# The convolution's LayerNorm inside a hybrid decoder layer: squares of the next tile ahead of this tile's norms, 1/std and shift in SBUF

## The diff under test

It changes at which place each step of this LayerNorm stands, and where 1/std and the shift lie.

- The squares of tile t + 1 stand behind chunks 11t + 6 and 11t + 7 (four blocks each), ahead of the norms of tile t, which move to 11t + 8 to 11t + 16. So the last two norms of a tile stand behind the next tile's `LN_ST`.
- The root on ScalarE moves one place back (`LN_SQRT`, 11t + 5), behind that place's sigmoid. The silus of a tile move from 11t + 11 to 11t + 17.
- The reciprocal and the shift become `rstd(t)`, for t > 0 behind the last norm of tile t - 1. 1/std goes to LNB and the shift to the SBUF buffer SG, no longer to BM and BQ. The copy to BM is gone. The matmuls of `LN_ST` wait for `D_STB(t-1)` instead of `D_CN(t-1, 7)`.
- The making of the tables for SO starts later and is set closer: `pre_c_ready` from BO 2 and 6 to BO 15 and 19, the eight parts from BO 10, 20, 30, ... to BO 21, 29, 37, GA 4, ..., GA 36. The SP queue's places follow.

```diff
-PRE_C_READY = {("BO", 2): 0, ("BO", 6): 1}
-PRE_C_DVE = {("BO", 10): 0, ("BO", 20): 1, ("BO", 30): 2, ("GA", 0): 3, ("GA", 10): 4, ("GA", 20): 5, ("GA", 30): 6, ("GA", 38): 7}
-PRE_C_PE = {("BO", 16): 0, ("BO", 26): 1, ("BO", 36): 2, ("GA", 6): 3, ("GA", 16): 4, ("GA", 26): 5, ("GA", 36): 6, ("SO", 2): 7}
-
-LN_SQ = {11 * t + i: (t, (2 * i, 2 * i + 1)) for t in range(NTI) for i in range(4)}
+PRE_C_READY = {("BO", 15): 0, ("BO", 19): 1}
+PRE_C_DVE = {("BO", 21): 0, ("BO", 29): 1, ("BO", 37): 2, ("GA", 4): 3, ("GA", 12): 4, ("GA", 20): 5, ("GA", 28): 6, ("GA", 36): 7}
+PRE_C_PE = {("BO", 26): 0, ("BO", 34): 1, ("GA", 1): 2, ("GA", 9): 3, ("GA", 17): 4, ("GA", 25): 5, ("GA", 33): 6, ("SO", 1): 7}
+
+LN_SQ = {i: (0, (2 * i, 2 * i + 1)) for i in range(4)}
+LN_SQ |= {11 * t + 6 + i: (t + 1, range(4 * i, 4 * i + 4)) for t in range(4) for i in range(2)}
 LN_ST = {11 * t + 4: t for t in range(NTI)}
-LN_NORM = {11 * t + n: (t, cs) for t in range(NTI)
-           for n, cs in ((5, (0,)), (6, (1,)), (7, (2, 3)), (8, (4,)), (9, (5, 6)), (10, (7,)))}
-LN_SILU = {11 * t + 11: (t, range(8)) for t in range(4)}
-LN_SILU |= {n: (LAST, cs) for n, (t, cs) in LN_NORM.items() if t == LAST}
+LN_SQRT = {11 * t + 5: t for t in range(NTI)}
+LN_RQ = {5: 0} | {11 * t + 5: t for t in range(1, NTI)}
+LN_NORM = {11 * t + n: (t, cs) for t in range(4) for n, cs in ((8, (0, 1)), (9, (2,)), (10, (3, 4)), (11, (5,)), (15, (6,)), (16, (7,)))}
+LN_NORM |= {50: (LAST, (0, 1)), 51: (LAST, (2, 3)), 52: (LAST, (4, 5)), 53: (LAST, (6,)), 54: (LAST, (7,))}
+LN_SILU = {11 * t + 17: (t, range(8)) for t in range(4)}
+LN_SILU |= {n + 1: (LAST, cs) for n, (t, cs) in LN_NORM.items() if t == LAST}
...
-            if k == 3:
+            if k == 16:
                 SP.wait_ge(*D_BBP.at(0))
...
-            if k == 13:
+            if k == 15:
                 load("s2", ("kw", 0), kwsc[0], *(AT["kw", e] for e in range(4)))
...
         load("s1", ("cs", 1), cssc[1], P_GA.at(0, 39), AT["cs", 2], AT["cs", 3])
-        cs_store(7)
...
             if t > 0:
-                PE.wait_ge(*D_CN.at(t - 1, 7))
+                PE.wait_ge(*D_STB.at(t - 1))
...
+            if n in LN_SQRT:
+                t = LN_SQRT[n]
+                nt = NT_OF[t]
                 ACT.wait_ge(*D_STA.at(t))
-                act(LNB[:, 0:nt], LNB[:, 0:nt], AF.Sqrt).then_inc(*A_STB.inc(t))
+                act(LNA[:, 0:nt], LNA[:, 0:nt], AF.Sqrt).then_inc(*A_STB.inc(t))
...
-                DVE.scalar_tensor_tensor(out=LNB[:, 0:nt], in0=PS[:, BQ, 0:nt], scalar=EPS, in1=LNA[:, 0:nt],
+                DVE.scalar_tensor_tensor(out=LNA[:, 0:nt], in0=PS[:, BQ, 0:nt], scalar=EPS, in1=LNA[:, 0:nt],
                                          op0=ALU.add, op1=ALU.subtract).then_inc(*D_STA.inc(t))
-                DVE.wait_ge(*A_STB.at(t))
-                dv(DVE.reciprocal(out=LNA[:, 0:nt], in_=LNB[:, 0:nt]))
-                dv(DVE.scalar_tensor_tensor(out=PS[:, BQ, 0:nt], in0=PS[:, BM, 0:nt], scalar=-1.0, in1=LNA[:, 0:nt],
-                                            op0=ALU.mult, op1=ALU.mult))
-                DVE.tensor_copy(out=PS[:, BM, 0:nt], in_=LNA[:, 0:nt]).then_inc(*D_STB.inc(t))
-                DVE.wait_ge(*D_STB.at(t))
+            if n in LN_RQ and LN_RQ[n] == 0:
+                rstd(0)
...
-                    dv(TTm(out=nrm(t, c), in0=tokens(CVN, t)[:, c, :], in1=PS[:, BM, 0:nt], op=ALU.mult))
-                    TTm(out=nrm(t, c), in0=nrm(t, c), in1=PS[:, BQ, 0:nt], op=ALU.add).then_inc(*D_CN.inc(t, c))
+                    dv(TTm(out=nrm(t, c), in0=tokens(CVN, t)[:, c, :], in1=LNB[:, 0:NT_OF[t]], op=ALU.mult))
+                    TTm(out=nrm(t, c), in0=nrm(t, c), in1=shift_row(t), op=ALU.add).then_inc(*D_CN.inc(t, c))
+            if n in LN_RQ and LN_RQ[n] > 0:
+                DVE.wait_ge(*D_CN.at(LN_RQ[n] - 1, 7))
+                rstd(LN_RQ[n])
+
+        def rstd(t):
+
+            nt = NT_OF[t]
+            DVE.wait_ge(*A_STB.at(t))
+            dv(DVE.reciprocal(out=LNB[:, 0:nt], in_=LNA[:, 0:nt]))
+            DVE.scalar_tensor_tensor(out=shift_row(t), in0=PS[:, BM, 0:nt], scalar=-1.0, in1=LNB[:, 0:nt],
+                                     op0=ALU.mult, op1=ALU.mult).then_inc(*D_STB.inc(t))
+            DVE.wait_ge(*D_STB.at(t))
+
+        def shift_row(t):
+            return view(SG, 0, [(1, 2 * NTMAX)]).bitcast(F32)[:, 0:NT_OF[t]]
```

More of the change, by code:

```diff
@@ L1997, in conv_ln @@
                 DVE.wait_ge(*A_STA.at(t))
-                DVE.scalar_tensor_tensor(out=LNB[:, 0:nt], in0=PS[:, BQ, 0:nt], scalar=EPS, in1=LNA[:, 0:nt],
+                DVE.scalar_tensor_tensor(out=LNA[:, 0:nt], in0=PS[:, BQ, 0:nt], scalar=EPS, in1=LNA[:, 0:nt],
                                          op0=ALU.add, op1=ALU.subtract).then_inc(*D_STA.inc(t))
-                DVE.wait_ge(*A_STB.at(t))
-                dv(DVE.reciprocal(out=LNA[:, 0:nt], in_=LNB[:, 0:nt]))
-                dv(DVE.scalar_tensor_tensor(out=PS[:, BQ, 0:nt], in0=PS[:, BM, 0:nt], scalar=-1.0, in1=LNA[:, 0:nt],
-                                            op0=ALU.mult, op1=ALU.mult))
-                DVE.tensor_copy(out=PS[:, BM, 0:nt], in_=LNA[:, 0:nt]).then_inc(*D_STB.inc(t))
-                DVE.wait_ge(*D_STB.at(t))
+            if n in LN_RQ and LN_RQ[n] == 0:
+                rstd(0)
             if n in LN_NORM:
                 t, cs = LN_NORM[n]
-                nt = NT_OF[t]
                 for c in cs:
```

## What the kernel has to compute

```python
glu = cg[..., :CONV_WIDTH] * jax.nn.sigmoid(cg[..., CONV_WIDTH:])
cv = causal_depthwise_conv(hist, p['conv_w'], p['conv_b'])           # width 31, 1024 channels
cv = jax.nn.silu(layer_norm(cv, p['conv_ln_g'], p['conv_ln_b']))     # the LN of this case
pb = cv @ p['w_b_out'] + p['b_b_out']
mix = (gate_a * pa + gate_b * pb) @ p['w_o'] + p['b_o']
```

## Where the time went without the edit

| | us |
|---|---|
| median of three runs | 1561.65 (1559.22 to 1564.43) |
| profiled execution, whole time | 1559.86 |
| its slowest core, first to last instruction | 1558.8 |
| its cores | 1543.3 to 1558.8 |

### Profiler output for the unedited kernel

How to read it: one execution, slowest core, us unless ns; L and a number is a source line. 1 busy time by engine, 2 the same in 40 slices (tenths; PEclk the granted TensorE clock), 3 DMA queues, 4 the chain that set the end, 5 groups by cost and what they waited for, 6 DMA issues and landing times.

```text
span 1558.8 us, 29974 instructions; the slowest of 8 cores (1543.3 to 1558.8 us)
## 1 busy us (share of the span) xinstructions
PE 1278.2 (82%) x11060; PEld 697.6 (45%) x11094; DVE 897.5 (58%) x1667; ACT 479.4 (31%) x845; POOL 362.9 (23%) x583
## 2 busy tenths in 40 slices
PE   2667888866548986599669999888999999999994
PEld 1335644544334443255444554445445545544442
DVE  5677377756336768774304698877332342345776
ACT  2336433322223682245534200223103303302221
POOL 5323207786787800000000000000000000001343
PEclk8879999989778998799879999999999999999997
DMA  8734541497992321264674235002303203203112
GB/s 173 172 90 125 165 145 60 123 308 196 311 252 80 72 40 36 62 172 136 202 190 94 37 130 146 1 28 55 55 1 59 51 1 57 53 0 68 68 68 82
DMA packets 67195, 162.14 MB, mean 104 GB/s; under 512 B 15199, under 2 KB 40991, under 8 KB 58701
## 3 DMA queue, kind: packets, MB, share of 16 engines
q1 hardware_dynamic: 59277, 109.67, 22.6%
q0 software_dynamic: 5040, 36.93, 13.6%
q10 hardware_dynamic: 2736, 13.63, 2.6%
HBM read 159.86 MB, written 38.72 MB: 127 GB/s over the span
## 4 chain that ended last, share of the span: by engine, by line
PE 55%; DVE 19%; issue 9%; DMA 8%; POOL 5%; ACT 3%; DVEq 1%; SPq 0%; POOLq 0%; ACTq 0%
PE PS L1200 20%; PE PS L1218 16%; PE PS L1209 7%; PE PS L1398 4%; DMA WSL<-winsc 3%; PE PS L1232 2%; DMA W<-wall 1%; DVE LN L2017 1%; POOL XH L1026 1%; POOL XH L1025 1%; DMA nim_s<-OST 1%; DVE R L2182 1%; POOL SCR L1023 1%; POOL SCR L1024 1%; DVE XH L1686 1%
## 5 line engine op out<-in xcount | busy, mean ns | idle before, releaser
L1218 PE MATMUL PS<-WSL,H 128*128 128x512 bf16 x1062 | 240.4, 381 | 11.7 <-DVE H L2140 10.6
L1017 POOL DMA_DIRECT2D WSL<-wall x26 | 14.7, 565 | 815.3 <-PE PS L1218 312.5
L1456 ACT ACTIVATE H<-PS,VECS 128x432 bf16<-128x432 f32 (+1 forms) x160 | 98.3, 622 | 311.7 <-PE PS L1200 311.7
L1209 PE MATMUL PS<-XB,WSL 128*128 128x440 bf16 (+1 forms) x800 | 158.0, 354 | 14.5 <-DMA W<-wall 9.9
L1218 PEld LDWEIGHTS PS<-WSL,H 128*128 128x128 bf16 x1088 | 106.4, 98 | 140.1 <-issue 13.9
L2214 DVE TENSOR_TENSOR R<-PS,R 128x512 f32<-128x512 f32 x136 | 94.0, 691 | 126.2 <-PE PS L1218 124.9
L2140 DVE TENSOR_TENSOR H<-H 128x432 bf16<-128x432 bf16 (+1 forms) x160 | 68.7, 439 | 127.4 <-ACT H L1456 126.8
L1200 PE MATMUL PS<-X,WSL 128*128 128x432 bf16 (+1 forms) x640 | 122.7, 353 | 5.6 <-DVE X L2196 5.6
L1200 PE MATMUL PS<-X,WS 128*128 128x432 bf16 (+1 forms) x640 | 119.6, 347 | 0.0
L1209 PEld LDWEIGHTS PS<-XB,WSL 128*128 128x128 bf16 x800 | 77.2, 98 | 88.5 <-issue 20.4
L1209 PE MATMUL PS<-XB,W 128*128 128x440 bf16 (+1 forms) x480 | 106.0, 376 | 9.1 <-DVE GL L1921 9.1
(11 more groups left out here) (218 smaller groups left out, 2046.0 us busy)
## 6 DMA issues: line engine op xcount, KB each, us to landing
WSL<-wall POOLq DMA_DIRECT2D x26, 1024.0 KB, 9.7
WSL<-winsc ACTq DMA_DIRECT2D x11, 1024.0 KB, 8.9
X<-gsc SPq DMA_DIRECT2D x32, 303.0 KB, 6.7
WA<-winsc SPq DMA_DIRECT2D x8, 1024.0 KB, 6.0
XS<-xp SPq DMA_DIRECT2D x15, 512.0 KB, 10.3
R<-xp SPq DMA_DIRECT2D x15, 512.0 KB, 5.5
yp<-R SPq DMA_DIRECT2D x15, 512.0 KB, 2.6
X<-gsc SPq DMA_DIRECT2D x32, 220.0 KB, 7.8
```

The source lines that it names most:

```text
L1209: ins = MM(shifts(b, t), lhsT=wm[:, kc, o4 * 128:(o4 + 1) * 128], rhs=x[:, kc], start=(kc == 0), stop=(kc == 7))
L1218: ins = MM(PS[:, b, :], lhsT=cols(act, 128 * r, 128)[:, kc, :], rhs=wm[:, kc, :], start=(kc == 0 and bias is None), stop=(kc == 7))
L1456: return ACT.activation(out=out, in_=in_, func=func, bias=bias, scale=scale)
```

## On the chip

New time over old: 0.9892, so faster.

The changed kernel takes 0.9892 of the time before, with a 95% interval from 0.9875 to 0.991. Of the median of 1562.88 us that the kernel before had beside it (four runs) that is 1546.0, a gain of 16.9 us; the forecast was 1544 and its range 1535 to 1554. The profiled execution took 1545.94, with cores from 1529.5 to 1544.9. (In some executions the cores of one die ran at a lower clock whatever the kernel; those are left out of every comparison here, and since two of the changed kernel's four were such, its raw median is 1581.61 and its ratio rests on the other two, 1545.94 and 1544.44.)

A forecast was written before the change was run, and what follows sets the result against it. TensorE was taken to set most of the time, VectorE its holes. SO starting 13.9 us earlier plus 4 in SO gave 17.9, taken as 17.5: 1559.9 - 17.5 = 1542.4 profiled, 1544 median, range 1535 to 1554.

The forecast's parts named there:

- Lap 1: GB, statistics of tile 0 to tile 1: no wait for squares, 19.5 us, a gain of 4.8.
- Lap 2: GB, statistics of tile 1 to tile 2: 6.7 us wait at chunk 24, ending at 556.5 instead of 554.6.
- the term of the norms: GB, tile 0's norms under POOL's scan: 0.38 us lost each, 2.0 us a block.
- Lap 3: GB, statistics of tile 2 to tile 3: 2.6 us wait at chunk 35, 23.8 us, ending at 580.3 instead of 578.3.
- The last statistics: BO, statistics of tile 4: the wait of 10.65 us for the last tile's squares is gone.
- BO: Waits of 8.4 us at chunk 12, 4.2 at chunk 16, about 2 at the first table; end 666.7, gain 15.9.
- GA: Stage between BO and SO: five tables instead of four, the first 0.9 us late, 64.0 + 2.0 us.
- SO: Stage after GA: the 2.80 us wait and some 1.3 of slow clock go, the 2.45 wait stays; gain 4.
- less arrives: SO, paced by transfers, gives nothing back, 1548; or a norm under POOL loses 0.7 us, 1549; chance 0.17.
- No contention: GB, lap 2: f32 norms pass POOL as the PSUM ones did, saving 4.4 us, 1540; chance 0.20.
- Full exclusion: GB: each norm of tile 0 loses 1.1 us under POOL, 11.5 of 17.5 lost, 1556; chance 0.07.
- slower: GB, lap 2: norms wait out more than one POOL instruction, 1570 at 2.0 us lost each; chance 0.06.

The follow-up runs named there:

- the six kernels with the same SO: Six follow-up kernels with the SO tables' parts and the GLU casts at the changed kernel's places; SO took 67.1 to 68.0 us.
- The later casts: GLU weight casts issued behind SO chunk 47 instead of 31: 0.9844 on the changed kernel, 0.9862 on the kernel before with the new table places.
- the tables alone: Kernel before the change with only the new places of SO's tables, its LayerNorm as before; ratio 0.9932.
- tables and SBUF operands: Kernel before the change with the new table places and 1/std and shift in SBUF, old LayerNorm order; ratio 0.9944.
- the new order and PSUM operands: Changed kernel with 1/std and shift in PSUM as before, so all eight norms stand ahead of the next statistics; ratio 0.9992.

## Afterwards

### Why the prediction came out, step by step

- **Lap 1** (19.5): 19.5. Squares 4.79 under the scan, done before TensorE comes.
- **Lap 2** (28.2): 27.4. The mechanism is as forecast, the term of the norms is too large: 0.22 and not 0.38 an instruction, 1.69 and not 2.0 a block, so that the variance came about 1.9 us sooner after the squares and the wait was 5.24 (5.2 to 6.4 over the cores), not 6.7. I had taken the loss of the squares as a fixed 0.3 an instruction; the f32 norms lose less in all. POOL's own loss, which the forecast had only as a "delayed scan" without a price, is larger than VectorE's (last section); it costs nothing in TensorE's laps.
- **Lap 3** (23.8): 23.9, the wait 2.81 for 2.6.
- **The last statistics**: no wait, as forecast. Statistics 3 to 4 took 19.4, where 35.4 stood.
- **BO**: 8.60 for 8.4, 4.62 for 4.2, 2.92 for 2 on the slowest core. There and on one other core BO ended 89.4 us behind the fourth statistics instead of 86.4; on the other six it was 86.3 to 86.4, the forecast (whose terms as listed add up to 86.2). What sets the two apart is the load of C, for which I had 1.1: VectorE waited 2.49 and 2.15 for it on these two and 0.6 to 1.0 on the six, and the first table came late by about as much (a wait of 2.92 and 2.58 against 1.0 to 1.4, with a slower clock behind it).

```profile
634.96 0.43 DVE L1695 TENSOR_SCALAR BBI<-BBI 128x512 f32<-128x512 f32 x1 [2.49 <-DMA BBI<-cim]
```

- **GA**: 66.4 for 66.0 on the slowest core, 67.1 in the mean (64.2 before); the wait at the third table 0.99 for 0.9.
- **SO** (a gain of 4): this step was too large, 1.6 in this execution and 2.5 to 3.4 in the six kernels with the same SO. The wait of 2.80 did go. The step rested on the words "if the state transfers follow table 7 as they do now"; the late ones do not hang on the table but on the GLU casts, which stand at the same chunk of SO as before. The later casts take 9.3 us off SO with the new LN and 8.3 with the old one (67.6 to 59.2). I had seen SO's DMA share of 0.74 and its idle 26 us, and had put only the two table waits of TensorE into the sum, without asking what VectorE's copies of states wait for.
- **Attribution**: the sum counted the move of `pre_c_ready` and the LN's order as one. The runs split the 13.0 us up to SO into 9.8 for the tables' places and 3.2 for the LN, and show that these hang together: the new order needs the SBUF operands, and with `pre_c_ready` ahead of the last norms half the gain goes. Most of the gain thus comes from the tables' places, though it is the LN's order that makes up most of the edit.

With 13.0 for 13.9 and 1.6 for 4 the gain is 14.6 where 17.5 was booked. The profiled execution, put at 1542.4, took 1545.94, 3.5 more: 2.9 of it are these two steps, and the rest is within what unchanged stretches differ between executions. The terms up to SO came out as forecast. That the median is within 2 us of 1544 is partly luck, as the stretch ahead of the first statistics alone was 1.5 us longer in this execution. Of the rivals, "less arrives" was nearest in its first half, SO paced by transfers, though by the landing of small ones behind the casts. "No contention" was wrong in kind, the norms do lose. "Full exclusion" and "slower" would have needed 1.1 or more an instruction in the mean, where 0.22 was measured; a loss of 0.8 to 1.0 came once, on six of the cores (last section).

The Trainium skill ("SBUF — State Buffer", "Who interferes with whom") sets apart a VectorE instruction with two SBUF inputs from one with at most one such input while GpSimd reads SBUF. The traces agree: the norms' first instruction with a PSUM operand took 592 to 614 ns over all forty, the scan included, and 0.60 to 0.62 in the new order, with two SBUF operands 0.71 to 1.02 us under the scan and 0.61 behind it.

### What to carry to other kernels

Find what each wait hangs on in the order of the engine that comes last: here an engine's order, not its load, made the holes, and moving the silus of three tiles by three chunks gave 10 us more, three times what the new LN order gave by itself. Before a gain is booked in a stretch paced by transfers, list the time to landing of its small transfers; 2 MB of weights issued 16 small chunks too soon held a 64 KB store up by 13 us. An edit that is worth nothing alone (operands in SBUF) can be what another edit needs, so take each part out of the new kernel as well as adding it to the old one.

### What the runs showed of the hardware

- VectorE's f32 instructions of 128x440 with two SBUF inputs took 0.84 us in the mean, from start to start, while GpSimd ran its scan (instructions of 128x160 and 128x32), against 0.62 without; the bf16 squares 0.60 against 0.31. The slow-down fell mostly on the first of the two dependent norm instructions (0.89 to 1.02, and 0.71 to 0.75). It grew with GpSimd's instruction: on six of the eight cores one norm of the changed kernel ran beside a GpSimd cast of 1.3 to 1.5 us and took 1.42 to 1.61. So the loss of 0.22 in the mean is what was measured beside short instructions. On the slowest core, VectorE and then GpSimd:

```profile
547.70 1.43 DVE L2018 TENSOR_TENSOR LN<-LN,SG 128x440 f32<-128x440 f32 x1
...
547.37 1.29 POOL L1062 CAST HB<-XH 128x1184 bf16<-128x1184 f32 x1
```

- GpSimd loses more than VectorE. The first transfer that it issues behind its scan came 39.9 us after the first statistics matmul before the change (mean of eight cores; 39.8 with the tables alone), 46.7 with the changed kernel and 45.1 with tables and SBUF operands: 5 to 7 us lost beside 12 to 16 norms whose instructions lost 0.2 each. With the new order and PSUM operands it came after 41.1, so most of this loss goes with the operands too. GpSimd's instructions by form, stretch 503 to 545 of the kernel before (busy, mean ns):

```profile
L1026 POOL TENSOR_TENSOR XH<-XH,SCR 128x160 f32<-128x160 f32 x7 | 4.0, 565 | 1.0
...
L1024 POOL TENSOR_TENSOR SCR<-XH,AI2P 128x160 f32<-128x160 f32 x6 | 3.2, 533 | 0.0
```

and 503 to 550 of the changed one:

```profile
L1028 POOL TENSOR_TENSOR XH<-XH,SCR 128x160 f32<-128x160 f32 x7 | 4.7, 668 | 1.0
L1026 POOL TENSOR_TENSOR SCR<-XH,AI2P 128x160 f32<-128x160 f32 x6 | 4.5, 755 | 0.0
```

  Neither engine is on the path there in the fast versions, so both losses were free; where GpSimd is the bound, they would not be.
- Beside two casting transfers of 1 MB issued by GpSimd, 64 KB stores of another queue took 18.8 us to land instead of 5.7 (median of three on the slowest core of the changed kernel), and 550 KB loads 12.2 and 16.2 instead of 5.6 and 7.7.
- What a wait of TensorE costs behind it: after a wait of 8.60 us 32 matmuls took 7.63 us, 0.24 each, at a granted clock of 0.79 of 2.4 GHz; after waits of 5.24 and 2.81 24 took 6.76 and 6.26, where 24 take 4.62 at full pace, 0.19 each. That is 1.5 to 2.1 us lost behind each, the forecast's 1.7. It is not so behind every such wait: in the kernel with PSUM operands those 4.62 us came right behind a wait of 2.84, at a granted clock of 1.00. The granted clock of the lap with the 5.24 wait was 0.87, that of the full lap 0.98.
